# Hybrid retention, latent attention and expert mixture: three groups of filler products on TensorE left out

## The edit

All calls of `keep_busy` in `mix_pe` (8, 2 and 4 products in layer 0; 13, 2 and 4 in layer 1) and the one at the head of `mla_pe` (3 products, with the wait that held them back) are left out. TensorE then only waits at these places. The fillers in the first microseconds of the program stay.

```diff
--- before.py
+++ after.py
@@ -2286,7 +2286,6 @@
                     pe.wait_ge(ada_col, ADA_FIRST + NT * HEADS)
                     for j in range(4):
                         prompt_state(j)
-                keep_busy(0, (8, 13)[layer])
                 pe.wait_ge(MS_["pick"], b["pick"] + 1)
                 for w in range(2):
                     last = tr(ps[0:CAP, 3, w * ROWS:(w + 1) * ROWS], PICK[0:ROWS, w, :], ROWS)
@@ -2296,7 +2295,6 @@
                 for w in range(2):
                     last = mm(ps[0:CAP, 1, w * NE:(w + 1) * NE], MIRROR[0:CAP], LISTS[0:CAP, w, 64:ROWS], True, True)
                 last.then_inc(MS_["pick_tr"], 1)
-                keep_busy(0, 2)
                 pe.wait_ge(MS_["pick"], b["pick"] + 3)
                 mm(ps[:, 2, 0:NE * CAPP], ONES[0:NE, :], PM[0:NE].rearrange("p e r -> p (e r)"), True, True).then_inc(MS_["pick_tr"], 1)
 
@@ -2386,7 +2384,6 @@
                 prompt_rows(range(0, 4))
                 prompt_rows(range(4, KD))
                 gather(0)
-                keep_busy(3, 4)
                 pe.wait_ge(MS_["xp_ev"], b["xp_ev"] + 2)
                 if not layer:
                     pe.wait_ge(ada_ready, 8)
@@ -2480,8 +2477,6 @@
                     pe.wait_ge(MA["ks_hi"], keys)
                     pe.wait_ge(MA["ks_lo"], keys)
 
-                pe.wait_ge(MS_["c_ev"], 2)
-                keep_busy(3, 3)
                 pe.wait_ge(MS_["c_ev"], 3)
                 norm_pe_tile(2, 0)
                 for s in range(2):
```

## The computation

```python
def expert_choice_ffn(h, w_router, w_gate, w_up, w_down):
    b, n, d = h.shape
    cap = EC_CAPACITY_FACTOR * n // N_EXPERTS          # 64 latent, 16 context tokens
    affinity = jax.nn.softmax((h @ w_router).astype(jnp.float32), axis=-1)
    gate, idx = lax.top_k(jnp.swapaxes(affinity, 1, 2), cap)
    xe = jax.vmap(lambda hb, ib: hb[ib])(h, idx)
    a = jnp.einsum('becd,edf->becf', xe, w_gate)
    u = jnp.einsum('becd,edf->becf', xe, w_up)
    ye = jnp.einsum('becf,efd->becd', jax.nn.silu(a) * u, w_down) * gate[..., None].astype(h.dtype)
    return jax.vmap(lambda yb, ib: jnp.zeros((n, d), yb.dtype).at[ib.reshape(-1)].add(yb.reshape(-1, d)))(ye, idx)

for i in range(DEPTH):                                  # DEPTH = 2
    ...
    y = retention_mixer(...) if i % 2 == 0 else mla(...)   # mla_context / mla_latent
    x = x + rms_norm(y, norm_post[i, 0]) * g1
    h = rms_norm(x, norm_pre[i, 1]) * (1.0 + sc2) + sh2
    x = x + rms_norm(expert_choice_ffn(h, ...), norm_post[i, 1]) * g2
```

## Baseline

| | |
|---|---|
| time, median of 3 runs (range) | 2221.35 us (2218.51 to 2223.68) |
| profiled execution: its time, its span | 2219.54 us, 2217.7 us |
| TensorE busy (matmul), mean granted clock | 2150.8 us (97%), 0.987 |
| VectorE, ScalarE, GpSimd busy | 1659.8, 1231.0, 205.8 us |
| chain that ended last, by engine | PE 92%, DVE 3%, ACT 3% |
| choice, layer 0: rounds on VectorE | 698.36 to 708.9 us of the span |
| choice, layer 1: end of VectorE's last step before TensorE's turn | 1630.48 us of the span |
| layer 1: the first fillers end and the turn follows | 1630.56 us of the span |
| TensorE idle ahead of the products at 747.32 us | 2.89 us |

### One profiled run, no edit

The page is one execution under the profiler, slowest core; times in us unless marked ns, Lnnn a source line. Parts: engine busy times, 40 slices in busy tenths (PEclk is TensorE's granted clock), DMA queues, the critical chain, the costliest instruction groups (busy, mean ns, idle before and its releaser), DMA issues.

```text
span 2217.7 us, 26580 instructions
## 1 busy us (share of the span) xinstructions
PE 2150.8 (97%) x9794; PEld 1487.3 (67%) x9794; DVE 1659.8 (75%) x1849; ACT 1231.0 (56%) x1302; POOL 205.8 (9%) x242
## 2 busy tenths in 40 slices
PE   7999999999998999999999999999989999999996
PEld 4868768768764666666666656788756666666664
DVE  4784775765767888888889765455488988888887
ACT  4312212213215778877787644445457778787874
POOL 1000000000021111110101020000121001110011
PEclk8999999999999999999999999999999999999998
DMA  8533444434425899999999920011079999999995
GB/s 291 171 126 123 141 124 143 152 123 147 155 80 219 313 398 405 394 385 396 383 380 384 363 84 23 1 38 40 36 283 359 404 400 386 394 381 387 382 378 202
DMA packets 181837, 552.94 MB, mean 249 GB/s; under 512 B 14405, under 2 KB 35514, under 8 KB 181242
## 3 DMA queue, kind: packets, MB, share of 16 engines
q1 hardware_dynamic: 173904, 529.96, 63.7%
q0 software_dynamic: 4992, 17.57, 3.1%
q10 hardware_dynamic: 2858, 4.29, 0.5%
HBM read 526.15 MB, written 25.62 MB: 249 GB/s over the span
## 4 chain that ended last, share of the span: by engine, by line
PE 92%; DVE 3%; ACT 3%; issue 1%; DMA 1%; POOL 1%; SPq 0%; POOLq 0%; ACTq 0%; DVEq 0%
PE ps L1953 87%; PE ps L1956 5%; DMA X<-in_x_prompt_dram 0%; ACT W_HI L350 0%; DVE B L1444 0%; POOL SMALL L666 0%; DVE X L1445 0%; POOL SMALL L665 0%; ACT QN_HI L350 0%; DVE B L1730 0%; DVE W_LO L1685 0%; DMA B<-xn_rows,ROWI 0%; ACT W L350 0%; ACT B L819 0%; DVE IDX L1645 0%
## 5 line engine op out<-in xcount | busy, mean ns | idle before, releaser
L1685 DVE TENSOR_TENSOR W_LO<-RAW_W,W_HI 128x2048 fp32r<-128x2048 f32 x384 | 872.9, 2294 | 138.0 <-ACT W_HI L350 133.8
L350 ACT ACTIVATE W_HI<-RAW_W 128x2048 fp32r<-128x2048 f32 x384 | 731.4, 1918 | 179.7 <-PE ps L1953 153.5
L1953 PE MATMUL ps<-W_HI,XET_HI 128*80 128x512 f32 x1056 | 335.9, 397 | 6.6 <-DVE B L1726 5.8
L1953 PE MATMUL ps<-W_LO,XET_HI 128*80 128x512 f32 x1056 | 332.2, 393 | 0.0
L1953 PE MATMUL ps<-W_HI,XET_LO 128*80 128x512 f32 x1056 | 332.0, 393 | 0.0
L1953 PEld LDWEIGHTS ps<-W_HI,XET_HI 128*80 128x80 f32 x1056 | 155.9, 149 | 93.2 <-DVE B L1726 6.7
L1953 PEld LDWEIGHTS ps<-W_LO,XET_HI 128*80 128x80 f32 x1056 | 157.0, 149 | 88.6 <-issue 1.6
L1953 PEld LDWEIGHTS ps<-W_HI,XET_LO 128*80 128x80 f32 x1056 | 156.7, 148 | 87.3 <-issue 1.1
L1411 DVE SCALAR_TENSOR_TENSOR ADA_SUM<-ADA_RAW,NCOL,ADA_SUM 128x512 f32<-128x512 f32 x280 | 191.2, 745 | 0.8 <-DMA ADA_RAW<-in_ada_w_dram 0.8
L1953 PE MATMUL ps<-W_HI,HTE_HI 128*80 128x512 f32 x480 | 150.1, 394 | 0.0
L1953 PE MATMUL ps<-W_LO,HTE_HI 128*80 128x512 f32 x480 | 149.4, 392 | 0.0
(11 more groups left out here) (284 smaller groups left out, 3223.7 us busy)
## 6 DMA issues: line engine op xcount, KB each, us to landing
RAW_W<-in_moe_w_gate_dram SPq DMA_DIRECT2D x128, 1024.0 KB, 6.3
RAW_W<-in_moe_w_up_dram SPq DMA_DIRECT2D x128, 1024.0 KB, 6.4
RAW_W<-in_moe_w_down_dram SPq DMA_DIRECT2D x128, 1024.0 KB, 7.1
ADA_RAW<-in_ada_w_dram SPq DMA_DIRECT2D x80, 512.0 KB, 3.6
RING_RAW<-in_ret_w_in_dram SPq DMA_DIRECT2D x48, 512.0 KB, 4.7
RING_RAW<-in_ret_w_out_dram SPq DMA_DIRECT2D x16, 512.0 KB, 4.5
W<-in_ada_w_dram SPq DMA_DIRECT2D x6, 1024.0 KB, 12.1
mix_rows<-B SPq DMA_DIRECT2D x10, 512.0 KB, 8.5
```

The costliest lines, as they stand in the source:

```text
L350: return nc.scalar.activation(out, in_, ACT.Copy, scale=scale)
L1685: V_.tensor_tensor(W_LO[:, slot], RAW_W[:, slot], W_HI[:, (place + i) % HSLOTS].bitcast(F32), ALU.subtract).then_inc(MS_["lo"], 1)
L1953: return T.matmul(out, lhsT, rhs, start=first, stop=last)
```

## Expected

Bound: a VectorE, ScalarE and DMA chain around the change, TensorE in the experts behind. About 5 us in layer 0, 4.5 in layer 1, 1 in latent attention, less some 0.7 freed, given as +9 us: 2230 us, range 2224 to 2236.

## On the chip

New time over old: 1.0026, so close to no change.

| | before | after |
|---|---|---|
| median of 11 runs (range) | 2218.96 us (2215.15 to 2223.68) | 2226.74 us (2222.43 to 2228.76) |
| ratio, 95% interval | | 1.0026 [1.0018, 1.0034], or +5.8 us (4.0 to 7.5) |
| span of the profiled execution | 2217.7 us | 2225.8 us |
| mean granted clock of TensorE | 0.987 | 0.977 |
| TensorE busy (matmul) | 2150.8 us | 2126.6 us |

The kernel is slower, although TensorE records 24 us less of work. The two medians lie 7.8 us apart, just above the interval of the ratio; these runs do not settle which is nearer, and the text goes by the ratio. The spans of the two profiled executions differ by 8.1 us, but not all of that belongs to the change: they are already 2.9 us apart at 603 and 606 us, ahead of the first place that differs, and 1.0 us of that is lost again before the first choice. So what follows compares lengths of stages, not positions.

The account below looks back on a forecast made before the run.

Parts of the forecast that it names:

- The fillers are under other work, so leaving them out frees next to nothing: Both choices: fillers fill TensorE's waiting time; leaving them out of the second frees some tenths of a microsecond at most.
- The small products that turn the choice, 0.3 us per layer: In the choices of experts: the small turning products, at the lower clock, add 0.3 us per layer.
- Context products and transposes of the gathered rows at half speed, 2.5 us per layer: Behind each choice: products (2.18 us) and transposes (1.09 us) take up to twice as long, 2.5 us per layer on the path.
- The experts' first products start cold, 1.6 to 2.8 us per layer: At the experts' start behind each choice: the first products run at the lower clock and lose 1.6 to 2.8 us per layer.
- Latent attention, +1 us: At latent attention: cold transposes ahead of it and a slightly longer slow stretch add about 1 us.
- Some 0.7 us of freed filler time: Credit in the sum: some 0.7 us of fillers freed by leaving them out, taken off the loss.
- The strongest rival: Before the experts: prompt and gathered rows restore the clock, DMA and VectorE hide the rest; 2221 us; same 0.13, faster 0.04.

## Afterwards

### Why the prediction held, and where its sum was too large

The main cause of the slowdown is TensorE's clock. Without the fillers the engine stands idle for 9.3 us in the first choice of experts and 12.2 us in the second; its granted clock falls to 0.50 (1.2 GHz) in the first and stays there through the second, and the work that follows each choice, which is on the path to the end, runs slow until the clock is back. With all three groups out the kernel took 2226.74 us against 2218.96, ratio 1.0026 [1.0018, 1.0034], and the two choices with their first experts grew by 3.27 and 2.97 us. That the presence of instructions is not what matters was shown by putting the same fillers in with 32 columns instead of 512: ratio 1.0022 [1.0012, 1.0031], and in the second choice the clock stood at 0.50 during 4.8 us in which TensorE issued them without a gap.

The Trainium skill, page "TensorE: Matmul & The Clock Gate", section "What's actually happening", says that "the default state is throttled, and activity releases the throttle". The traces agree: 0.50 in the second choice, where the engine only waits, and 1.00 in the stretch of the four fillers where only those ahead of the experts were put back.

Point by point:

- **The fillers are under other work, so leaving them out frees next to nothing.** Right. The chain of waits put 12.2 us of them on the path of the second choice, but VectorE's last step ended only 0.08 us before they did. A chain names the last engine to be done, not the time that would be won without it: the stage from that choice to the experts grew by 2.97 us instead of losing 12. From the opening transposes to the turn of the choice it is 13.44 us in both layers of both kernels.
- **The small products that turn the choice, 0.3 us per layer.** Right: 0.35 us in either layer.
- **Context products and transposes of the gathered rows at half speed, 2.5 us per layer.** Too large: 1.6 us in either layer. The context products did go from 2.2 to 3.8 us, but in layer 0 the clock came back during the transposes (1.33 us against 1.09), and in layer 1 the slower context products used up 0.4 us in which the engine had waited for the gather's DMA.
- **The experts' first products start cold, 1.6 to 2.8 us per layer.** Right in layer 0, 2.5 us (8.26 against 5.76), and just below that range in layer 1, 1.3 us (7.06). With only the four fillers ahead of the experts put back they took 5.77 us in layer 0, and the total fell from +5.8 to +2.2 us (0.0 to 4.4). With only the fillers inside the choices put back they took 7.17 and 8.49 us, and the total was +3.1 us (0.9 to 5.3). So either place costs about half of the loss on its own, and neither carries it alone.
- **Latent attention, +1 us.** Wrong in size: less than 0.1 us in the traces. From the transposes to the second group of products it is 13.75 us after the change and 13.67 before. With only its three fillers left out the kernel took 2218.74 us, ratio 0.9996 [0.9986, 1.0006]. Its transposes lose 0.9 us, but the products behind them start at the lower clock with or without the fillers, behind two waits of 2.0 and 1.7 us that lie in between; with the fillers they took 10.05 us, in the four profiles without them 8.78 to 9.26. The prediction had this slow stretch a little longer, and it was shorter.
- **Some 0.7 us of freed filler time.** Nothing was freed inside the choices, as the 13.44 us above show, and ahead of the experts the wait for the gathered rows took the fillers' place: in layer 1 it is 7.27 us from the context products to the experts in the kernel before, and 7.27 us with only the fillers inside the choices put back.

The sum was given as 9 us, though its terms, 5 and 4.5 and 1 less 0.7, come to 9.8; the ratio says 5.8 (4.0 to 7.5). The terms for the context products (0.9 us per layer too much) and for latent attention (1 us too much) were over-sized, and layer 1's cold start was priced inside the range instead of just below it. As the traces have them the terms come to 7.8 us. The other 1.5 us are luck of the draw, which the sum did not have: the second expert's first products, behind 2.9 us of idle time that both kernels have, took 1.2 and 0.3 us less in the execution after the change. The predicted 2230 us also started from 2221.35 us, 2.4 us above the later median of the kernel before. The strongest rival, that the prompt rows and the gathered rows bring the clock back before the experts start and so little is lost (2221 us), failed for a reason that the trace shows: they did bring it back in layer 0, but the engine then waits 2.4 us until the gathered rows are split into halves, and the experts start at 1.2 GHz again.

### What to carry to other kernels

A filler is worth what the work behind it would lose at the lower clock, and only if that work is on the path and no further long wait lies in between: here the same kind of product was worth about 6 us in and behind the two choices and nothing that could be measured ahead of the latent attention, where waits of 2.0 and 1.7 us followed it. Where a wait is broken by a short burst of work, both halves need filling; filling one half gave back 2.7 or 3.6 us of the 5.8. Judge a filler by the durations of the products behind it, not by the chain of waits, which shows it as path time whenever it ends last.

### What the runs showed of the hardware

- An idle time of 2.9 us was mostly, but not always, enough to lose the clock: the same 24 expert products behind it took 8.53 and 7.34 us in the kernel before, 7.35 and 7.05 us after the change, and 5.77 and 5.76 us at full clock in one layer each of two other runs; over all six profiles it was slow in 10 cases of 12.
- The price of a cold start is a draw. The Trainium skill, page "TensorE: Matmul & The Clock Gate", section "What's actually happening", says that for modelling "the ramp penalty is <1% of a typical kernel span; don't fit to a specific cold count". The traces agree: all the cold starts that the change added came to 0.26%, and one and the same start cost between 0 and 2.8 us.
- Full-size fillers do not guarantee the clock either. In the run without latent attention's fillers the eight products of the first choice ended 2.4 us before the choice did (1.0 us in the kernel before, where the products ahead of them had run slower, 4.57 against 3.60 us), the clock was 0.55 over the stretch of the context products, and these took 3.53 us in spite of them.
